# One body per expert tiling that branches straight back to the loop's head, with the branch announced; the 32-column tiling is left out

## The diff under test

Each engine's loop is now written by a function `experts`. Its head reads the expert's count, and a chain of compares takes the place of the tree. Each tiling's body begins with a prefetch hint for the branch at its own end, and ends by raising the counter and branching itself: to the loop's head while experts are left, else to the loop's end by one more jump (the last body needs none). The G body stands directly behind the head, then P, P and H, P and F. The H tiling is gone from the table. PE's wait for `hTe_ready` moves from the loop's head into the body, behind the choice of the tiling. DVE's additions to the accumulator move from the common end into each body.

```diff
-TILINGS = [(H, False, "H"), (G, False, "G"), (P, True, None), (P + H, True, "H"), (2 * P, True, "F")]
+TILINGS = [(G, False, "G"), (P, True, None), (P + H, True, "H"), (2 * P, True, "F")]
...
-        def by_count(eng, count, body, lo=0, hi=len(TILINGS) - 1):
...
+        def experts(eng, name, body):
+            only = bass.OrderedEngineSet([eng.engine])
+            at = nc.alloc_registers(f"{name}_expert", engines=only)
+            nc.regs_mov(at, 0)
+            nc.br(f"{name}_experts", engines=only)
+            with nc.body(f"{name}_experts", valid_engines=only):
+                e = nc.snap(at, min_val=0, max_val=NE - 1)
+                count = eng.value_load(cnt[0:1, bass.ds(e, 1)], min_val=0, max_val=LAT)
+                for i, tiling in enumerate(TILINGS):
+                    asks = nc.cur_bb
+                    if i < len(TILINGS) - 1:
+                        eng.br_lt(count, tiling[0] + 1, on_true=f"{name}_tiling_{i}", on_false=f"{name}_over_{i}")
+                        nc.switch_bb(f"{name}_tiling_{i}", parent=asks)
+                    back = eng.mark_branch_hint_location()
+                    body(e, Tiling(*tiling))
+                    nc.regs_alu(at, at, 1, op=ALU.add)
+                    ends = nc.cur_bb
+                    last = f"{name}_last_{i}" if i < len(TILINGS) - 1 else f"{name}_end"
+                    eng.br_lt(at, NE, on_true=f"{name}_experts", on_false=last).branch_hint(back)
+                    if i < len(TILINGS) - 1:
+                        nc.switch_bb(last, parent=ends)
+                        eng.br(f"{name}_end")
+                        nc.switch_bb(f"{name}_over_{i}", parent=asks)
+            nc.switch_bb(f"{name}_end")
...
+                pe.wait_ge(sem("hTe_ready"), e + 1)
                 if not v.p:
                     pe.sem_inc(sem("turned_p"), 4)
...
-            with pe.Fori(0, NE) as e:
-                count = pe.value_load(cnt[0:1, bass.ds(e, 1)], min_val=0, max_val=LAT)
-                pe.wait_ge(sem("hTe_ready"), e + 1)
-                by_count(pe, count, lambda v: expert(e, v))
+            experts(pe, "pe", expert)
...
-            with dve.Fori(0, NE) as e:
-                count = dve.value_load(cnt[0:1, bass.ds(e, 1)], min_val=0, max_val=LAT)
-                by_count(dve, count, lambda v: expert(e, v))
-                for t in range(2):
-                    dve.wait_ge(sem("sc_psum"), e * 2 + t + 1)
...
+            experts(dve, "dve", expert)
```

More of the change, by code:

```diff
@@ L1317, in expert @@
                     turned_back()
-            with act.Fori(0, NE) as e:
-                count = act.value_load(cnt[0:1, bass.ds(e, 1)], min_val=0, max_val=LAT)
-                by_count(act, count, lambda v: expert(e, v))
+            experts(act, "act", expert)
             rows(0, 2, 1, "fin", lambda b: fin_row[:, b * 512:b * 512 + 512])
@@ L1736, in expert @@
                            .then_inc(sem("fin_v"), 1)
+                for t in range(2):
+                    dve.wait_ge(sem("sc_psum"), e * 2 + t + 1)
+                    for half in range(2):
+                        part = acc[:, t, half * 512:half * 512 + 512]
+                        dve.tensor_tensor(part, part, ps[:, (4, 6)[t] + half, :], ALU.add).then_inc(sem("acc_added"), 1)
+                dve.wait_ge(sem("acc_added"), e * 4 + 5)
             dve.wait_ge(sem("ex_ready"), 1)
```

## What the kernel has to compute

```python
def moe_swiglu(h, router, w1, w3, w2):
    logits = (h @ router).astype(jnp.float32)
    top_val, top_idx = lax.top_k(logits, TOP_K)          # TOP_K = 2
    top_w = jax.nn.softmax(top_val, axis=-1)
    combine = jnp.sum(jax.nn.one_hot(top_idx, N_EXPERTS) * top_w[..., None], axis=-2)
    y = jnp.zeros_like(h)
    for e in range(N_EXPERTS):                            # 8
        y = y + combine[..., e:e + 1] * swiglu(h, w1[e], w3[e], w2[e])   # 1024 -> 3584 -> 1024
    return y
```

## The kernel as it stood

| | |
|---|---|
| time, three runs | 2372.14 us median (2367.51 to 2373.7) |
| the profiled execution | 2373.04 us, span 2371.3 us |
| expert loop in it | from about 1277 us to about 2356 us of the span |
| PE busy | 2022.3 us (85%) |
| DVE busy | 728.1 us (31%) |
| ACT busy | 563.2 us (24%) |
| all transfers | 492.95 MB, mean 208 GB/s |
| granted TensorE clock, mean | 0.946 |

### One profiled run, no edit

The page is one execution under the profiler, slowest core; times in us unless marked ns, Lnnn a source line. Parts: engine busy times, 40 slices in busy tenths (PEclk is TensorE's granted clock), DMA queues, the critical chain, the costliest instruction groups (busy, mean ns, idle before and its releaser), DMA issues.

```text
span 2371.3 us, 25578 instructions
## 1 busy us (share of the span) xinstructions
PE 2022.3 (85%) x10115; PEld 1300.0 (55%) x10116; DVE 728.1 (31%) x1156; ACT 563.2 (24%) x930; POOL 17.8 (1%) x24
## 2 busy tenths in 40 slices
PE   6999999988999998899987767585858586999896
PEld 4757766776777787767985222222212121665585
DVE  1047632223222234166323000000000002465586
ACT  2125321113122222233312000000000001454474
POOL 0000000000000000000000000000000000000000
PEclk8999999999999999999997989898989899999898
DMA  8740002323454522220343989898989899676593
GB/s 308 258 144 1 1 26 81 107 71 107 176 179 159 196 91 80 91 71 1 107 160 119 409 304 410 309 409 311 406 324 398 348 369 376 214 251 213 212 375 142
DMA packets 182094, 492.95 MB, mean 208 GB/s; under 512 B 8706, under 2 KB 76712, under 8 KB 175784
## 3 DMA queue, kind: packets, MB, share of 16 engines
q1 hardware_dynamic: 179888, 488.14, 55.2%
q10 hardware_dynamic: 2040, 2.41, 0.3%
HBM read 489.48 MB, written 1.05 MB: 207 GB/s over the span
## 4 chain that ended last, share of the span: by engine, by line
PE 68%; DMA 21%; issue 5%; DVE 3%; ACT 2%; DVEq 0%; ACTq 0%; SPq 0%
DMA ring<-in_moe_w 19%; PE ps L912 7%; PE ps L893 7%; PE ps L590 6%; PE ps L803 5%; PE ps L726 4%; PE ps L942 4%; PE ps L780 4%; PE ps L755 3%; PE ps L783 3%; PE ps L784 3%; PE ps L698 3%; PE ps L737 2%; PE ps L739 2%; PE ps L738 2%
## 5 line engine op out<-in xcount | busy, mean ns | idle before, releaser
L912 PE MATMUL ps<-ring,R_mem 128*64 128x512 f32 (+3 forms) x2048 | 362.4, 517 | 160.3 <-issue 92.2
L912 PEld LDWEIGHTS ps<-ring,R_mem 128*64 128x64 f32 (+1 forms) x2048 | 118.3, 136 | 387.6 <-issue 227.5
L1679 DVE TENSOR_TENSOR e_parts<-ring,e_parts 128x2048 fp32r<-128x2048 f32 x84 | 192.0, 2291 | 98.5 <-ACT e_parts L1239 98.2
L953 PE MATMUL ps<-ring 128*64 128x512 f32 (+1 forms) x896 | 177.7, 553 | 41.7 <-DMA ring<-in_moe_w 36.4
L1697 DVE TENSOR_TENSOR R_mem<-R_mem,ps 128x512 f32<-128x512 f32 (+2 forms) x28 | 16.4, 587 | 610.6 <-PE ps L912 610.6
L1239 ACT ACTIVATE e_parts<-ring 128x2048 fp32r<-128x2048 f32 x84 | 160.6, 1916 | 134.5 <-PE ps L912 62.4
L893 PE MATMUL ps<-e_parts,he_parts 128*128 128x512 f32 x672 | 165.8, 401 | 26.4 <-issue 17.0
L893 PEld LDWEIGHTS ps<-e_parts,he_parts 128*128 128x128 f32 x672 | 125.9, 191 | 62.0 <-issue 24.8
L780 PE MATMUL ps<-hT_hi,w_parts 128*128 128x512 f32 x352 | 140.0, 398 | 9.3 <-DMA ring<-in_dense_w 5.8
L783 PE MATMUL ps<-hT_lo,w_parts 128*128 128x512 f32 x352 | 138.4, 393 | 0.0
L784 PE MATMUL ps<-hT_hi,w_parts 128*128 128x512 f32 x352 | 138.2, 393 | 0.0
(11 more groups left out here) (254 smaller groups left out, 2392.3 us busy)
## 6 DMA issues: line engine op xcount, KB each, us to landing
ring<-in_moe_w SPq DMA_DIRECT2D x336, 1024.0 KB, 13.2
ring<-in_w_ada SPq DMA_DIRECT2D x48, 1024.0 KB, 7.1
ring<-in_dense_w SPq DMA_DIRECT2D x33, 1024.0 KB, 9.9
ring<-in_w_in SPq DMA_DIRECT2D x22, 1024.0 KB, 8.0
ring<-in_w_out SPq DMA_DIRECT2D x8, 1024.0 KB, 6.2
ring<-in_w_o_mla SPq DMA_DIRECT2D x8, 512.0 KB, 3.5
ring<-in_w_o_gqa SPq DMA_DIRECT2D x8, 512.0 KB, 4.6
ring<-in_w_in SPq DMA_DIRECT2D x4, 768.0 KB, 8.1
```

What stands on the lines that cost most here:

```text
L912: mm = pe.matmul(ps[v.width * c:v.width * c + v.width, v.up_t[m] + half, at:at + wide], hTe[:, k, v.at:v.at + v.width], w[:, kk * cols + c ...
L953: mm = pe.matmul(ps[v.width * cc:v.width * cc + v.width, v.y_t_bank, 0:n], gT_t(i)[:, v.width * c:v.width * c + v.width], w[:, at + cc * n ...
L1679: dve.tensor_tensor(e_parts[:, j % 3, 1, :], ring[x_slot(j)][:, 0:2048], e_parts[:, j % 3, 0, :], ALU.subtract).then_inc(sem("x_lo"), 1)
```

## Measured

Faster: a run takes 3.5% less time than it did.

The changed kernel takes 2288.39 us (median of 4 runs, 2287.35 to 2290.61), the kernel before, measured beside it, 2371.61 (4 runs, 2367.51 to 2373.7). The ratio is 0.965, with a 95% interval of 0.964 to 0.967: 83 us less. The prediction said 2286, and 2278 to 2304.

What follows compares the result with a forecast made beforehand. PE's code fetches at expert turns were taken to stall PE and transfers, with transfers pacing 64-column experts; 73.8 + 4.0 + 9.1 + 2.1 - 2.1 = 86.9 us less, forecast 2286, range 2278 to 2304 (8 in 10).

Steps and rivals of the forecast that it cites:

- Turns between 64-column experts: Five turns of the expert loop: PE starts right behind its scatter and transfers never stop; 73.8 us saved.
- I take no fetch: At the five turns, PE's one remaining jump, back to the loop's head, loads no code; one fetch would leave most savings.
- price of 6.1 us a jump: PE's turn between experts: 19.2 us less 0.9 for a turn without fetch, over three long jumps, while transfers are busy.
- The body takes three packets: 64-column body on PE: three code packets per expert outside the turn, so little has been loaded since the head.
- Two lines of 16 KiB: Skill's instruction memory rule: two lines filled in sequence; a three-packet body would push out the head, every turn paying.
- the first rival: Five turns: PE still fetches the head each time, hint doing nothing and code not kept; 2301 us, chance 0.13 with cases between.
- The jump back still fetches: Five turns: hint does nothing, PE's code is not kept, transfers pause 1 to 3 us; 2301 us, chance 0.13 with cases between.
- The hint takes the place of fetching ahead: 128-column bodies on PE: later pieces fetched only when reached, 98 us lost; 2384 us, chance 0.04, mostly below full price.
- The gap is not the jumps: PE's idle gap at turns comes from something staying at the head, register load or semaphore; 2372 us, chance 0.03.
- Entry: Before the first expert: PE's 5.35 us wait with a jump over the 32-column body falls to 0.9; 4.0 us saved.
- Seventh and eighth expert: PE's starts of the two 128-column experts come earlier, released by DVE: 9.1 us saved at the seventh, 2.1 at the eighth.
- The end: After the eighth expert: DVE gets a jump and a wrongly announced branch before line 1754; 2.1 us lost, bounds 0 to 3.9.

Runs made afterwards that it cites:

- run 120: Not a run or kernel: part of "straight code that had run 120 us before", meaning PE executed that body code 120 us earlier.

## Review

### Where the prediction held and where it did not

*Turns between 64-column experts.* The size held: 72.7 us where 73.8 were put. The step "I take no fetch" came true, but for a reason left half open: it stood on ACT's kept code and on the hint, and the hint has no part in it (2286.43 without it). The prediction also took the number of long jumps left for what matters; but the kernel with only the tiling dropped still makes two long jumps and pays for neither after the first time. The price of 6.1 us a jump was right as a price of a fetch under load (6.23 and 6.55 us where a single one stood alone), and wrong as a price of a jump. The clue lay in the rows and was mentioned against a rival: nine packets between two visits of the head, and three of them in the middle of the body, which is straight code that had run 120 us before. "The body takes three packets" was misread, too: two more of the six in the turn are its first ones, so five were loaded since the head. Straight code that is fetched anew in every pass says that the whole set is too large, not that branches are dear. The 1.1 us missing come from the turn's pace, 108.12 us against 107.9 put.

*Two lines of 16 KiB.* From the Trainium skill ("Runtime: NRT & Kernel Launch", "Instruction fetch mechanics") the prediction weighed this one sentence against ACT's row, and made it the first rival. For PE the runs show four times as much: eight packets kept, with 108.12 us a turn and no fetch. The size that the same section of the Trainium skill gives PE agrees with them. Had the nine packets of the earlier trace rows been set beside that size, the place of the limit could have been forecast.

*The rivals.* "The jump back still fetches" (2301) is refuted by the absence of q8 from 1380 to 1920. Its price for one fetch in a turn, 2 us, stood near the truth: the first turns of the kernel without the tiling (110.48 us) and of the old loop with the hint (111.60) each have one, and are 2.4 and 3.5 us longer than 108.12; the ring covers the rest of the 6. "The hint takes the place of fetching ahead" is refuted by the seventh expert, 194.29 us with a hint at its top against 194.35 without. "The gap is not the jumps", taken as the head's own work, falls with the 1.92 us from scatter to matmul.

*Entry.* 3.7 of 4.0 at the first scatter. The cost of an entry without a jump was put at 0.9; the trace has 1.85, from DVE's last piece to PE's start:

```profile
1277.15 0.80 DVE L1665 TENSOR_SCALAR R_mem<-ps,A,mod 128x512 f32<-128x512 f32 x1
...
1279.80 11.75 PE L929 MATMUL ps<-ring,R_mem 128*64 128x256 f32 x72 [3.15 <-issue]
```

*Seventh and eighth expert.* Their starts came as worked out, released by DVE and 8.8 and 2.4 us earlier; the upper bound of 2.1 for the eighth was too low, as DVE's turn fell to 1.66 us and not to the 1.99 it was worked out from. What was missed is inside the eighth: it takes 2.2 us more from PE's start to the scatter. Stretches of 2 us after PE's start, first of the kernel before, then of the changed one (the third column from the right is the PE clock):

```profile
2224.52:2226.52 2.00, 2.00 (x5) 1.61 (x6) 2.00 (x1) 0.00 (x0) 0.00 (x0) 0.50 0.00 0
2226.52:2228.52 2.00, 2.00 (x8) 1.58 (x7) 2.00 (x2) 0.00 (x0) 0.00 (x0) 0.71 0.04 8
2228.52:2230.52 2.00, 2.00 (x11) 1.63 (x10) 0.35 (x1) 1.48 (x1) 0.00 (x0) 1.00 0.27 33
```
```profile
2136.92:2138.92 2.00, 2.00 (x5) 1.61 (x6) 2.00 (x1) 0.00 (x0) 0.00 (x0) 0.50 0.00 0
2138.92:2140.92 2.00, 2.00 (x6) 1.52 (x5) 2.00 (x2) 0.00 (x0) 0.00 (x0) 0.50 0.04 8
2140.92:2142.92 2.00, 2.00 (x7) 1.62 (x6) 0.35 (x1) 0.48 (x1) 0.00 (x0) 0.61 0.00 0
2142.92:2144.92 2.00, 2.00 (x11) 1.61 (x10) 0.53 (x1) 1.44 (x1) 0.00 (x0) 1.00 0.62 115
```

After a pause of 7 to 9 us PE starts at the lower level (0.50, 1.2 GHz) and gets the upper one some 3 us after its start before, some 5 after the change: 1.1 us lost. A second pause, near the expert's end, costs another 0.9 in the same way: eight transposes take 1.97 us at the lower level where they took 1.09. The first loss came with the change: the kernel run again needs 111.41 us from PE's start to these transposes, 111.40 in the first profile, 110.27 before. Over all the kernels of this document, in the eight profiles in which PE had paused 7.0 to 7.3 us there, the lower level lasts 5.1 to 5.7 us from its start; in the three with pauses of 6.5, 9.4 and 9.6 us it lasts 3.0 to 3.2. The prediction put nothing here for an earlier start. The second half differs between two runs of the changed kernel: from the transposes to the scatter they need 19.1 and 17.5 us, 18.0 before. So about half of the 2.2 us came with the change, and the rest changes from run to run.

*The end.* 2.9 us where 2.1 were put, and that the size was near is luck: the price was the difference of two turns of DVE, neither of which has a wrong announcement. The prediction named the jump and the announcement without telling them apart; the runs show 0.5 us for the jump alone (0.75 - 0.21), nothing for the announcement alone (0.22), and 2.9 for both together.

The sum missed by 4.4 us: 2.2 by the eighth expert, 1.1 by the turns, 0.8 by the end, and the rest in tenths. The range, which was set for other mishaps, held. The forecast of 2286 is not what its last step gives: the median of 2372.14 less 86.9 is 2285.2.

### What to carry to other kernels

When an engine stands still at a loop's turn with "issue", read the instruction queue by pass before looking at the branches: the same number of packets in every pass, some of them from the middle of straight code, means that the set is larger than what the engine keeps, and any cut that makes it fit (a body that nobody takes, a packet at the loop's end, another place of the head) gives all or nearly all of the gain at once (2286 to 2296 us here). Near that limit the place of the code is part of the kernel: the same instructions took 2296 or 2372 us, so an unrelated edit may lose it all, and a set well below the limit is worth having. An announced branch that was not taken cost DVE 2.2 to 2.3 us where a jump followed it and nothing where none did, and in a loop whose set fits without it the hint brought nothing.

### What the runs showed of the hardware

- PE keeps eight packets of 16 KB and loses all in a cycle of nine: 0 packets of q8 per pass against 9, 108.12 us a turn against 122.2.
- A single jump on PE to code that is not held, with transfers near 400 GB/s, is a wait of 6.2 to 6.6 us; the ring of slabs hid all but 2.4 to 3.5 of it.
- With a hint, the packet behind the announced branch is not fetched: one packet in the first turn, not two; in the new loop two packets from 1280 to 1380 us with the hint, three without.
- With the hint, the branch out of the new loop took DVE 3.09 and 2.99 us where it took 0.75 without; out of the old loop, with no jump behind the branch, it took 0.22 with the hint and 0.21 without. Why is not shown.
- PE's lower clock (1.2 GHz) lasted 3.0 to 5.7 us after its start of the eighth expert, with a pause of 6.5 to 9.6 us ahead of it, and not longer for the longer pauses.
